# The first expert's token rows by products with 0/1 matrices instead of a trip through memory

## The chip, the cores and the metric

The kernel runs on one core of a Trainium2 chip. The core has a matrix engine (TensorE, PE in the profile; its weight loads are PEld), three elementwise engines (VectorE or DVE, ScalarE or ACT, GpSimd or POOL), a queue engine (SyncE or SP) that here only issues transfers, and 16 DMA engines that move data between the device's memory (HBM) and the core's own memory (SBUF). TensorE writes to eight accumulation banks (PSUM). The engines run their own instruction streams and meet by semaphores. The metric is the device time of one execution in microseconds (us), as the median of several runs.

## The reference

Two layers of a streaming encoder over 256 tokens of width 1024. What matters here is the last sub-layer of the second layer: every token goes to the 2 best of 8 experts, each a gated two-matrix network, and the two results are mixed with softmax weights.

```python
def moe_swiglu(h, w_router, b_router, w_up, w_down):
    t = h.reshape(b_ * s, d)                                   # 256 x 1024
    logits = (t @ w_router).astype(jnp.float32) + b_router     # 256 x 8
    top_vals, top_idx = lax.top_k(logits, TOP_K)               # 2 of 8
    weights = jax.nn.softmax(top_vals, axis=-1)
    combine = jnp.sum(jax.nn.one_hot(top_idx, N_EXPERTS) * weights[..., None], axis=1)
    out = jnp.zeros_like(t)
    for e in range(N_EXPERTS):                                 # w_up[e]: 1024 x 7168, w_down[e]: 3584 x 1024
        out = out + combine[:, e:e + 1] * swiglu(t, w_up[e], w_down[e])
    return out.reshape(b_, s, d)
```

All inputs are 32-bit floats. The expert weights are 8 x 44 MB, read once each.

## The kernel before

The program is written out by hand engine by engine; the order in the code of an engine is the order in which it runs. The first 740 us are the dense layers. Then comes the expert part.

**The router.** After the last layer norm, `hs` holds the 256 rows that the experts read, as 2 tiles of 128 tokens. TensorE turns them (L763), multiplies them with the router's matrix and turns the logits back (L808). VectorE adds the bias (L1996), finds the two largest of eight (L2000 to L2006), and writes `mask2`, a 0/1 matrix of token by expert (L2007), which raises `rank_in`. TensorE multiplies `mask2` with a strictly triangular matrix of ones (L1144 to L1148, the bank `rank`): that gives `place`, each token's rank among the tokens of an expert. VectorE copies it out (L2011), works out a slot number for each of a token's two picks (L2023 to L2040, `slot_of`; expert 0 has slots 0 to 127, expert 1 the next 128, and so on), and then the softmax weights and a list for experts with more than 128 rows (to L2054).

**The rows' way to an expert.** GpSimd scatters the token rows into the array `slots` in HBM by `slot_of` (four indirect transfers, L2225, semaphore `slots_in`). SyncE waits for all of them and reads the 128 rows of the first expert back into `tok` (`slot_rows(0)`, L670, semaphore `rows_in`). TensorE turns `tok` into two banks (`rows_T`, L1156), ScalarE copies each bank to `heT_hi` (L1468, a rounded high part), VectorE subtracts to get `heT_lo` (`tokens_lo`, L2019), and the item loop begins. For the later experts the same reading and turning (L1167) is done inside the item before.

**The item loop.** An item is one expert: 14 units of up weights and 7 of down weights, each 2 MB, in a ring of three places. Each unit has two halves, the pieces. For every piece ScalarE makes a high part `w_hi` (L1482; L1463 for the first two pieces) and VectorE a rest `w_lo` (`rest`, L1599); TensorE then does 12 products of 128x512 for an up piece (L751 to L753: rest with high rows, high with low rows, high with high). A unit's place in the ring is free once both of its rests are made, and then SyncE fetches the unit three further on. There are three piece buffers, so piece n's high part waits until TensorE is through piece n-3.

SyncE's queue around the change, in the kernel before: units 0 to 2 of the first expert, the wait for `slots_in`, `slot_rows(0)`, units 3 to 6, each when the place is free, then `next_rows(0)` (the rows of the second expert, when `tok` is read), and units 7 on.

VectorE's queue: the layer norm's last steps (L1649, L1650), the rests of pieces 0 and 1, the router's steps, the slots, the weights, `tokens_lo` twice, the item loop.

Of the kernel before, what the change touches and what calls it, by code (L numbers as in the profile page):

```python
# [240 lines left out]
class Steps:  # L241
# [19 lines left out]
SEMS = (  # L261
    "consts_in ident_in positions_in x_in c_in convw_in abw_in gates_in sinks_in bias_in gdnw_in ln_in gnw_in ret_in router_in late_in "
    "c_act pads_zero angle_ready trig_ready cond_used h_ready norm_in normed mod_ready gate_in gate_exp conv_done q_act k_act v_act squared "
# [8 lines left out]
def trunk(nc, x, c, positions, cond_w, cond_b, ln_w, ln_b, ev_w_in, ev_conv_w, ev_a_log, ev_dt_bias,  # L272
# [9 lines left out]
    with ExitStack() as ctx:  # L282
# [162 lines left out]
        over_hot, over_id = mt(3, NE), mt(3)  # L445
        logit_rows = mt(SEQ)[0:NE]

        TWO_PARTS = ("ffn_up", "od_qk")
# [151 lines left out]
        def _(sp):  # L600
# [75 lines left out]
            for a in range(RING):  # L676
                slot_read(sp, last_in[a])
                expert_unit(0, a, a)
            sp.wait_ge(S["slots_in"], 16 * 2 * NT)
            slot_rows(0)  # L680
            for a in range(RING, N_UNITS + 1):
                split(sp, "w_lo", 0, 2 * (a - RING) + 2)
                expert_unit(a // N_UNITS, a % N_UNITS, a)
                if a == 2 * RING:
                    next_rows(0)
            with sp.Fori(1, NE) as it:
# [25 lines left out]
        def _(pe):  # L712
# [445 lines left out]

            pe.wait_ge(S["rows_in"], 16)
            turn_tokens(lambda half: to_fill(pe, "rows_T", half))  # L1160

            def item(it, late=0):
# [25 lines left out]
                for i in range(N_DOWN):  # L1188
                    item_taken(pe, it, "act_T", i)
                    for half in range(2):  # L1190
                        w = piece(N_UP + i, half, lambda a: a.rearrange("p (k n) -> p k n", n=D))
                        for h, (bank, full) in enumerate(outs):
                            for k in range(2):
                                ch = 4 * i + 2 * half + k
                                last = three(bank[:], (eT_hi[:, ch], eT_lo[:, ch]),
                                             [a[:, k, h * 512:(h + 1) * 512] for a in w],
                                             ch == 0, ch == 4 * N_DOWN - 1)
                            if half and i == N_DOWN - 1:
                                last.then_inc(full, 1)
                        if half == 0:  # L1200
                            last.then_inc(S["piece_used"], 1)
                            if i == 0:
                                act_turn(N_PAIRS - 1)
                            if i == 1:

                                pe.wait_ge(S["rows_in"], it * 16 + 32)
                                turn_tokens(lambda part: item_to_fill(pe, it, "rows_T", part))
                        elif i < N_DOWN - 1:
                            last.then_inc(S["down_units"], 1)
# [311 lines left out]
        def _(dve):  # L1521
# [468 lines left out]
            stage_end(2, lambda t: residual(1, 2, lambda t, half: ("od_out", t, half), t), 1, 3)  # L1990
            for n in range(2):
                rest(0, n, 0, n)

            dve.wait_ge(S["late_in"], 16)
# [12 lines left out]
            tt(mask2, eq1, eq2, ALU.add).then_inc(S["rank_in"], 1)  # L2007
            tt(e12, m2, m1, ALU.subtract).then_inc(S["route_in"], 1)

            bank, free = filled(dve, "rank")  # L2010
# [4 lines left out]
            def tokens_lo(half, bank_free_, count):  # L2015
# [3 lines left out]
                tt(heT_lo[:, to], heads(bank), heT_hi[:, to].bitcast(F32), ALU.subtract).then_inc(free, 1)  # L2019

            V.wait()

# [31 lines left out]
            nc.vector.tensor_copy(over_int[0:1, 0:3], over_id[0:1, :]).then_inc(S["over_ready"], 1)  # L2054
            for half in range(2):
                tokens_lo(half, filled(dve, "rows_T", half), 1 + half)

# [196 lines left out]
```

## Time and profile before

| | us |
|---|---|
| median of three runs | 1795.37 (1793.43 to 1796.3) |
| span of the profiled execution, first to last instruction | 1792.2 |
| TensorE busy | 1618.9 (90%) |
| VectorE busy | 1278.1 (71%) |
| ScalarE busy | 1036.0 (58%) |
| mean granted TensorE clock (1 is full speed) | 0.951 |

The profile is of one execution, and of that only the span is on record, not its own device time; the three runs lie 1.2 to 4.1 us above the span. In the rows below times count from the span's start. The expert part runs from 740 us to the end. "Idle before <- releaser" in a row is how long the engine had stood still before this instruction and whose work ended that. A number in front of a row is a start, and a length stands behind it.

### The profile page before, as it was taken

How to read it: one execution, taken by the hardware profiler on the slowest of the kernel's cores; microseconds unless marked ns; L12 is line 12 of the kernel's file. 1: busy time of each engine (PE TensorE's matmuls, PEld its weight loads, DVE VectorE, ACT ScalarE, POOL GpSimd, SP SyncE). 2: the span in 40 equal slices, each digit the busy share in tenths (PEclk: the TensorE clock that was granted, in tenths of full speed). 3: DMA queues.
4: the chain of work that ended last, by engine and by line, in shares of the span. 5: the costliest groups of instructions: out<-in, count | busy, mean ns of one | idle time of the engine just before them, and what ended most of it. 6: DMA issues, size and time to landing. Idle time of an engine off the chain costs nothing.

```text
span 1792.2 us, 21770 instructions
## 1 busy us (share of the span) xinstructions
PE 1618.9 (90%) x7776; PEld 1296.2 (72%) x7776; DVE 1278.1 (71%) x1145; ACT 1036.0 (58%) x895; POOL 108.7 (6%) x88
## 2 busy tenths in 40 slices
PE   3888996999969999659999999999999999999992
PEld 1774765877857777448878878788788787887881
DVE  1275546555466665749888889788888888898885
ACT  1332223444434544347777777777777777777773
POOL 0431310010001001100000000000000000000000
PEclk8888998999989999769999999999999999999996
DMA  9347895955436444459999999999999999999993
GB/s 331 115 164 288 300 323 171 321 172 188 156 126 198 147 145 161 164 197 381 366 375 376 371 366 371 364 372 362 376 383 364 366 373 373 361 369 369 381 365 109
DMA packets 235672, 517.88 MB, mean 289 GB/s; under 512 B 9000, under 2 KB 41024, under 8 KB 235520
## 3 DMA queue, kind: packets, MB, share of 16 engines
q1 hardware_dynamic: 229472, 494.62, 76.0%
q10 hardware_dynamic: 3136, 12.32, 1.9%
q0 software_dynamic: 3008, 10.20, 1.9%
q8 instruction: 35, 0.57, 0.1%
q14 instruction: 21, 0.17, 0.0%
HBM read 509.77 MB, written 13.63 MB: 292 GB/s over the span
## 4 chain that ended last, share of the span: by engine, by line
PE 84%; DVE 7%; issue 3%; ACT 3%; DMA 2%; ACTq 0%; POOL 0%; SPq 0%; DVEq 0%; POOLq 0%
PE bank L751 25%; PE bank L753 24%; PE bank L752 24%; PE bank L730 2%; PE bank L914 2%; DMA ring<-in_cond_w 2%; PE bank L1167 1%; PE bank L746 1%; DVE w_lo L1599 1%; ACT w_hi L1482 1%; DVE small L1634 1%; DVE hs L1628 1%; PE bank L1156 1%; PE bank L763 0%; ACT w_part L1268 0%
## 5 line engine op out<-in xcount | busy, mean ns | idle before, releaser
L1599 DVE TENSOR_TENSOR w_lo<-ring,w_hi 128x2048 fp32r<-128x2048 f32 x338 | 769.8, 2291 | 138.4 <-ACT w_hi L1482 137.6
L1482 ACT ACTIVATE w_hi<-ring 128x2048 fp32r<-128x2048 f32 x336 | 643.1, 1917 | 189.6 <-PE bank L753 184.6
L751 PE MATMUL bank<-w_lo,heT_hi 128*128 128x512 f32 x896 | 358.2, 400 | 15.0 <-DVE w_lo L1599 13.1
L753 PE MATMUL bank<-w_hi,heT_hi 128*128 128x512 f32 x896 | 353.0, 394 | 0.0
L752 PE MATMUL bank<-w_hi,heT_lo 128*128 128x512 f32 x896 | 352.5, 393 | 0.0
L1588 DVE TENSOR_TENSOR w_part<-ring,w_part 128x1024 fp32r<-128x1024 f32 x148 | 182.9, 1242 | 222.9 <-ACT w_part L1268 222.3
L1268 ACT ACTIVATE w_part<-ring 128x1024 fp32r<-128x1024 f32 (+1 forms) x162 | 169.1, 1049 | 254.2 <-PE bank L753 249.5
L751 PEld LDWEIGHTS bank<-w_lo,heT_hi 128*128 128x128 f32 x896 | 170.4, 190 | 53.2 <-DVE w_lo L1599 16.9
L753 PEld LDWEIGHTS bank<-w_hi,heT_hi 128*128 128x128 f32 x896 | 170.2, 190 | 36.8
L752 PEld LDWEIGHTS bank<-w_hi,heT_lo 128*128 128x128 f32 x896 | 170.5, 190 | 34.4
L751 PE MATMUL bank<-w_part,hT_hi 128*128 128x512 f32 (+1 forms) x448 | 178.9, 399 | 14.4 <-DVE w_part L1588 14.4
L751 PE MATMUL bank<-w_lo,eT_hi 128*128 128x512 f32 x448 | 175.7, 392 | 0.0
L752 PE MATMUL bank<-w_part,hT_lo 128*128 128x512 f32 (+1 forms) x448 | 175.2, 391 | 0.0
L753 PE MATMUL bank<-w_part,hT_hi 128*128 128x512 f32 (+1 forms) x448 | 174.9, 390 | 0.0
L753 PE MATMUL bank<-w_hi,eT_hi 128*128 128x512 f32 x448 | 174.7, 390 | 0.0
L752 PE MATMUL bank<-w_hi,eT_lo 128*128 128x512 f32 x448 | 174.5, 390 | 0.0
L751 PEld LDWEIGHTS bank<-w_part,hT_hi 128*128 128x128 f32 x448 | 85.7, 191 | 35.0 <-issue 11.8
L753 PEld LDWEIGHTS bank<-w_part,hT_hi 128*128 128x128 f32 x448 | 85.5, 191 | 17.7
L752 PEld LDWEIGHTS bank<-w_part,hT_lo 128*128 128x128 f32 x448 | 85.7, 191 | 17.4 <-issue 0.7
L753 PEld LDWEIGHTS bank<-w_hi,eT_hi 128*128 128x128 f32 x448 | 84.1, 188 | 17.6
L752 PEld LDWEIGHTS bank<-w_hi,eT_lo 128*128 128x128 f32 x448 | 84.1, 188 | 17.2
L751 PEld LDWEIGHTS bank<-w_lo,eT_hi 128*128 128x128 f32 x448 | 84.1, 188 | 17.1
(327 smaller groups left out, 1562.9 us busy)
## 6 DMA issues: line engine op xcount, KB each, us to landing
ring<-in_moe_w_up SPq DMA_DIRECT2D x226, 1024.0 KB, 7.1
ring<-in_moe_w_down SPq DMA_DIRECT2D x112, 1024.0 KB, 6.4
ring<-in_cond_w SPq DMA_DIRECT2D x24, 2048.0 KB, 9.1
ring<-in_ffn_w_up SPq DMA_DIRECT2D x22, 1024.0 KB, 8.1
ring<-in_od_w_in SPq DMA_DIRECT2D x8, 2048.0 KB, 7.7
ring<-in_ev_w_in SPq DMA_DIRECT2D x5, 2048.0 KB, 12.4
ring<-in_ffn_w_down SPq DMA_DIRECT2D x5, 2048.0 KB, 7.6
ring<-in_od_w_in SPq DMA_DIRECT2D x8, 1024.0 KB, 8.1
```

The costliest lines, as they stand in the source:

```text
L730: last = mm(bank[32 * j:32 * j + 32, :], zc[:, k, 31 - col:63 - col], w[:, k], start=(l, u) == COND_BATCHES[b][0] and k < 4, stop=False)
L746: mm(bank[:], cond_row[:, col:col + 1].broadcast_to([P, P]), acc[:, b % 2], start=True, stop=True) \
L751: mm(bank, lhs[0], rhs[1], start=start, stop=False)
L752: mm(bank, lhs[1], rhs[0], start=False, stop=False)
L753: return mm(bank, lhs[0], rhs[0], start=False, stop=stop)
L914: last = mm(bank[:, h * P:(h + 1) * P], lhs[:, n], rhs[:, n], start=True, stop=True)
L1156: last = nc.tensor.transpose(bank[:, j * P:(j + 1) * P], tok[:, k * P:(k + 1) * P], ident)
L1167: last = nc.tensor.transpose(bank[:, j * P:(j + 1) * P], e_a[:, j * P:(j + 1) * P], ident)
L1268: f(part_buffer(key, 0), slot_part(act, key), ACT.Copy).then_inc(S["w_hi"], 1)
L1482: f(w_hi[:, (n + 2 * late) % 3], w[:, half * PIECE:(half + 1) * PIECE], ACT.Copy) \
L1588: tt(part_buffer(key, 1), slot_part(dve, key), part_buffer(key, 0).bitcast(F32), ALU.subtract).then_inc(S["w_lo"], 1)
L1599: tt(w_lo[:, buf], at, w_hi[:, buf].bitcast(F32), ALU.subtract).then_inc(S["w_lo"], 1)
```

## The change

For the first expert the rows come straight out of `hs`. VectorE builds `first_hot` from the ranks, for each of the two token tiles a 128x128 matrix that has a 1 where a token has picked expert 0 and its rank is the column's number. TensorE multiplies it with the token rows, 16 products of 128x128 into the two `rows_T` banks, which gives the expert's rows already turned. `slot_rows(0)` is gone, and the wait for the scatter stands in front of the read for the second expert. The slot numbers, and with them the scatter, move behind `tokens_lo`. The rests of pieces 0 and 1 move: the first behind the router's steps, the second behind `first_hot`.

```diff
@@ SyncE
             for a in range(RING):
                 slot_read(sp, last_in[a])
                 expert_unit(0, a, a)
-            sp.wait_ge(S["slots_in"], 16 * 2 * NT)
-            slot_rows(0)
             for a in range(RING, N_UNITS + 1):
                 split(sp, "w_lo", 0, 2 * (a - RING) + 2)
                 expert_unit(a // N_UNITS, a % N_UNITS, a)
                 if a == 2 * RING:
+                    sp.wait_ge(S["slots_in"], 16 * 2 * NT)
                     next_rows(0)
@@ TensorE
-            pe.wait_ge(S["rows_in"], 16)
-            turn_tokens(lambda half: to_fill(pe, "rows_T", half))
+            pe.wait_ge(S["hot_ready"], 1)
+            for half in range(2):
+                bank, full = to_fill(pe, "rows_T", half)
+                for j in range(4):
+                    k = 4 * half + j
+                    for t in range(NT):
+                        last = mm(bank[:, j * P:(j + 1) * P], hs[:, t, k * P:(k + 1) * P], first_hot[:, t],
+                                  start=(t == 0), stop=(t == NT - 1))
+                last.then_inc(full, 1)
...
-                                pe.wait_ge(S["rows_in"], it * 16 + 32)
+                                pe.wait_ge(S["rows_in"], it * 16 + 16)
@@ VectorE
             stage_end(2, lambda t: residual(1, 2, lambda t, half: ("od_out", t, half), t), 1, 3)
-            for n in range(2):
-                rest(0, n, 0, n)
-
             dve.wait_ge(S["late_in"], 16)
...
             tt(mask2, eq1, eq2, ALU.add).then_inc(S["rank_in"], 1)
             tt(e12, m2, m1, ALU.subtract).then_inc(S["route_in"], 1)
+            rest(0, 0, 0, 0)
...
+            V.wait()
+            for t in range(NT):
+                last = ts(first_hot[:, t], iota, place[:, t, 0:1], mask2[:, t, 0:1], ALU.is_equal, ALU.mult)
+                if t < NT - 1:
+                    V.do(last)
+            last.then_inc(S["hot_ready"], 1)
+            rest(0, 1, 0, 1)
+            for half in range(2):
+                tokens_lo(half, filled(dve, "rows_T", half), 1 + half)
+            dve.wait_ge(S["hot_ready"], 1)
             V.wait()

             V.do(ts(past, place, float(P), None, ALU.is_ge))
...
             nc.vector.tensor_copy(over_int[0:1, 0:3], over_id[0:1, :]).then_inc(S["over_ready"], 1)
-            for half in range(2):
-                tokens_lo(half, filled(dve, "rows_T", half), 1 + half)
```

The order of instructions shows the moves (`[waits ...]` are the semaphores that an instruction waits for; line numbers after the change are 1 to 15 higher). VectorE from the layer norm's end to the router's first steps, before: the two rests (L1599) stand ahead of the logits (L1996).

```order
L1649 TENSOR_TENSOR xs<-xs,ln 128x1024 [waits normed,ln_in]
L1650 TENSOR_TENSOR xs<-xs,ln 128x1024 [waits dve_step]
L1599 TENSOR_TENSOR w_lo<-ring,w_hi 128x2048 [waits w_hi,ln_done]
L1599 TENSOR_TENSOR w_lo<-ring,w_hi 128x2048 [waits w_hi]
L1996 TENSOR_TENSOR mod<-bank,mod 128x16 [waits bank_full0,late_in]
L2000 TENSOR_REDUCE mod<-mod 128x2 [waits bank_free0]
```

VectorE after the change, from `mask2` (L2011) to the first step of the slots (L2038); rests are L1606, `first_hot` L2028, `tokens_lo` L2024.

```order
L2011 TENSOR_TENSOR mod<-mod 128x16 [waits dve_step]
L2012 TENSOR_TENSOR mod<-mod 128x2
L1606 TENSOR_TENSOR w_lo<-ring,w_hi 128x2048 [waits w_hi]
L2016 COPY mod<-bank 128x16 [waits bank_full1]
L2017 COPY mod<-bank 128x8
L2028 TENSOR_SCALAR mod<-mod 128x128 [waits dve_step,bank_free1]
L2028 TENSOR_SCALAR mod<-mod 128x128
L1606 TENSOR_TENSOR w_lo<-ring,w_hi 128x2048 [waits w_hi]
L2024 TENSOR_TENSOR heT_lo<-bank,heT_hi 128x512 [waits tok_hi,bank_full2]
L2024 TENSOR_TENSOR heT_lo<-bank,heT_hi 128x512 [waits tok_hi,bank_full3]
L2038 TENSOR_SCALAR mod<-mod 128x16 [waits dve_step,hot_ready]
```

Both rests now stand behind the routing, and the low halves of the first expert's rows stand ahead of the slots instead of behind everything. TensorE between the rank products and the item loop, before:

```order
L1148 MATMUL bank<-mod,cst 128x8
L1156 MATMUL bank<-cst,arena 128x128 [waits bank_free2,rows_in]
L1156 MATMUL bank<-cst,arena 128x128 x3
L1156 MATMUL bank<-cst,arena 128x128 [waits bank_free3]
L1156 MATMUL bank<-cst,arena 128x128 x3
```

And after:

```order
L1148 MATMUL bank<-mod,cst 128x8
L1165 MATMUL bank<-mod,hs 128x128 [waits bank_free2,hot_ready]
L1165 MATMUL bank<-mod,hs 128x128 x7
L1165 MATMUL bank<-mod,hs 128x128 [waits bank_free3]
L1165 MATMUL bank<-mod,hs 128x128 x7
```

Eight turns that waited for rows from memory (`rows_in`) have become sixteen products that wait for VectorE (`hot_ready`).

## Rows read from the trace of the kernel before

**Rows 1.** The page's chain that ended last: shares of the span by engine.

```profile
PE 84%; DVE 7%; issue 3%; ACT 3%; DMA 2%; ACTq 0%; POOL 0%; SPq 0%; DVEq 0%; POOLq 0%
```

**Rows 2.** Waits, 790 to 1755 us: total us, times, longest.

```profile
ACT w_hi L1482 <- DMA ring<-in_moe_w_up: 4.9, 4, 1.8
...
PE bank L751 <- DVE w_lo L1599: 13.1, 7, 2.0
```

**Rows 3.** The chain in order of time, 770 to 781 us: start, length, what.

```profile
773.09 4.00 DMA slots<-hs,slot_of
777.11 3.37 DMA arena<-slots
```

**Rows 4.** VectorE in order of time: start, us, line, operation, [idle before <- releaser].

```profile
754.20 1.23 DVE L1650 TENSOR_TENSOR xs<-xs,ln 128x1024 f32<-128x1024 f32 x1
...
758.02 2.29 DVE L1599 TENSOR_TENSOR w_lo<-ring,w_hi 128x2048 fp32r<-128x2048 f32 x1 [0.27 <-ACT w_hi L1463]
760.23 0.17 DVE L1996 TENSOR_TENSOR mod<-bank,mod 128x16 f32<-128x16 f32 x1
...
765.30 0.17 DVE L2011 COPY mod<-bank 128x16 f32<-128x16 f32 x1 [2.34 <-PE bank L1148]
...
765.58 0.18 DVE L2023 TENSOR_SCALAR mod<-mod 128x16 f32<-128x16 f32 x1
...
767.96 0.17 DVE L2040 CAST slot_of<-mod 128x4 int32<-128x4 f32 x1
...
770.17 0.16 DVE L2054 CAST over_int<-mod 1x3 int32<-1x3 f32 x1
782.37 0.69 DVE L2019 TENSOR_TENSOR heT_lo<-bank,heT_hi 128x512 fp32r<-128x512 f32 x1 [12.04 <-ACT heT_hi L1468]
783.22 0.69 DVE L2019 TENSOR_TENSOR heT_lo<-bank,heT_hi 128x512 fp32r<-128x512 f32 x1 [0.16 <-ACT heT_hi L1468]
```

**Rows 5.** TensorE in order of time, the same columns.

```profile
756.25 0.29 PE L808 MATMUL bank<-cst,mod 8*128 8x8 f32 x2 [0.47 <-ACT mod L1250]
762.98 0.57 PE L1144 MATMUL bank<-mod 128*128 128x8 f32 x2 [6.45 <-issue]
...
780.52 1.97 PE L1156 MATMUL bank<-cst,arena 128*128 128x128 f32 x8 [15.26 <-DMA arena<-slots]
784.37 0.79 PE L751 MATMUL bank<-w_lo,heT_hi 128*128 128x512 f32 x1 [1.89 <-DVE heT_lo L2019]
...
789.51 0.39 PE L751 MATMUL bank<-w_lo,heT_hi 128*128 128x512 f32 x1
...
792.26 0.39 PE L751 MATMUL bank<-w_lo,heT_hi 128*128 128x512 f32 x1
```

**Rows 6.** ScalarE in order of time, the same columns.

```profile
781.67 0.60 ACT L1468 ACTIVATE heT_hi<-bank 128x512 fp32r<-128x512 f32 x1 [18.48 <-PE bank L1156]
...
783.14 1.28 ACT L1482 ACT_TABLE_LOAD   x1
784.43 1.91 ACT L1482 ACTIVATE w_hi<-ring 128x2048 fp32r<-128x2048 f32 x1
```

**Rows 7.** SyncE's queue in order of time, the same columns.

```profile
777.50 28.48 SPq L659 DMA_DIRECT2D ring<-in_moe_w_up  x8
806.02 0.50 SPq L670 DMA_DIRECT2D arena<-slots  x1
```

**Rows 8.** Windows: busy us (count) by engine, then TensorE clock, DMA share, GB/s.

```profile
780.00:785.00 5.00, 2.60 (x10) 2.10 (x11) 1.38 (x2) 3.05 (x4) 0.00 (x0) 0.50 1.03 383
...
789.00:789.50 0.50, 0.50 (x3) 0.37 (x2) 0.00 (x0) 0.00 (x0) 0.00 (x0) 0.69 0.00 0
...
815.00:820.00 5.00, 5.00 (x24) 4.14 (x23) 4.15 (x3) 4.26 (x3) 0.00 (x0) 1.00 1.05 388
```

**Rows 9.** Groups by shape: x count | total busy us, mean ns of one.

```profile
L914 PE MATMUL bank<-arena 128*128 128x128 f32 x256 | 30.4, 277 | 0.0
```

**Rows 10.** The same view for VectorE.

```profile
L1545 DVE TENSOR_SCALAR arena<-cst,small 128x136 f32<-128x136 f32 x2 | 0.5, 286 | 0.0
```

More of the change, by code:

```diff
@@ L261 @@
 SEMS = (
-    "consts_in ident_in positions_in x_in c_in convw_in abw_in gates_in sinks_in bias_in gdnw_in ln_in gnw_in ret_in router_in late_in "
+    "hot_ready consts_in ident_in positions_in x_in c_in convw_in abw_in gates_in sinks_in bias_in gdnw_in ln_in gnw_in ret_in router_in late_in "
     "c_act pads_zero angle_ready trig_ready cond_used h_ready norm_in normed mod_ready gate_in gate_exp conv_done q_act k_act v_act squared "
@@ L446, in trunk @@
         logit_rows = mt(SEQ)[0:NE]
+        first_hot = mt(NT, P)
         TWO_PARTS = ("ffn_up", "od_qk")
```

## The prediction

> **What bounds the kernel now.** I read the page's chain first, then the waits of the expert stage, then the chain and the engines' timelines around its start. The chain that ended last is 84% TensorE [rows 1], so time goes away where TensorE starts sooner or stands still less. Inside the expert stage it hardly stands still: from 790 to 1755 us it waited 13.1 us in all for a rest, in 7 pieces [rows 2]. The stage runs at TensorE's pace, and its end moves with its start. The start is another matter. The rank products begin at 762.98 and the next work of TensorE is at 780.52, after 15.26 us of idling that ended with rows from memory [rows 5]. In that gap the chain runs through VectorE's slot numbers (to 768.13 [rows 4]), then GpSimd's scatter, whose last transfer landed at 773.09 + 4.00 = 777.09, then the read of the first expert's rows, 3.37 us [rows 3]. Then come eight turns, the split into high and low rows, and the first weight product at 784.37 [rows 5]. Ahead of the gap, VectorE finished the layer norm at 754.20 + 1.23 = 755.43 and began the logits only at 760.23, because two rests of 2.29 us stand between [rows 4]; the router's bank had been full at 756.25 + 0.29 = 756.54 [rows 5].
>
> **The change, step by step.** I follow one chain to the first weight product and give each event its new time.
>
> *Logits to rank.* With the rests out of the way the logits begin when their bank is full, at 756.6 instead of 760.23: 3.6 us. The rank products follow 762.98 - 760.23 = 2.75 us later, at 759.35, and VectorE reads the rank bank 765.30 - 762.98 = 2.32 us after that, at 761.67 [rows 4, 5].
>
> *The first rest.* It costs nothing where it stands now: before, VectorE idled 2.34 us for the rank bank [rows 4], and the rest takes 2.29. If the rank products ran at full clock that cover would shrink, and the rest would hold the chain for up to about 1 us.
>
> *The 0/1 matrices.* Rank copies take 765.58 - 765.30 = 0.28 us [rows 4]. Then there are two new VectorE instructions of 128 columns. Their form isn't in the trace; the nearest is a one-scalar operation of 136 columns at 286 ns [rows 10], from above, and the 16-column ones at 0.18 us [rows 4] from below. I take the upper: 0.57 us. `first_hot` stands at 761.67 + 0.28 + 0.57 = 762.5, and TensorE starts at 762.6.
>
> *The sixteen products.* A 128x128 product of 32-bit floats is in the trace at full clock only: 30.4 / 256 = 0.119 us [rows 9]. Around 780 the granted clock was 0.50 [rows 8], the lower of its two levels (1.2 of 2.4 GHz), where eight turns of the same size took 1.97 us, 0.246 each [rows 5], and twice 0.119 is 0.238. So 0.24 each, 1.92 us for a half of eight. The bounds are 0.12 (full clock) and, if accumulating pairs with token rows as weights went no better than two such products one after another, 0.48; nothing in the trace points to the latter. They can't cost less than nothing: sixteen products stand where eight turns stood, and both are counted in the times here. Before, ScalarE's copy started 781.67 - 780.52 = 1.15 us after four turns began, 0.17 more than their length [rows 5, 6]. The first half is therefore copied at 762.6 + 1.92 + 0.17 = 764.7, the second at 766.6.
>
> *The second rest* runs on VectorE from 762.5 to 764.8, under the products: free, as the first low half can't start before 764.7 + 0.70 = 765.4 (782.37 - 781.67 = 0.70 [rows 4, 6]).
>
> *The low halves and the start.* The second low half starts at 766.6 + 0.70 = 767.3, and the first weight product 784.37 - 783.22 = 1.15 us after it [rows 4, 5]: 768.45. Before it was 784.37. **The start moves by 15.9 us.** Of that 3.6 come from the logits and the other 12.3 from the trip through memory, less the new work.
>
> *What is late next.* The slot numbers, the softmax weights and the overflow list, 765.58 to 770.17 + 0.16 = 770.33, 4.75 us in all [rows 4], now stand between `tokens_lo` and the item loop, so on VectorE in front of the rest of piece 2. The low half ends at 768.0, this chain at 772.75, the rest at 775.05. ScalarE has the high part ready sooner: its table load began at 783.14, right behind the last row copy, and the high part ended at 784.43 + 1.91 = 786.34, 3.2 us later [rows 6]; the last row copy now ends at 766.6 + 0.6 = 767.2, so the high part at 770.4. TensorE needs piece 2 after two pieces, which took 792.26 - 784.37 = 7.89 us [rows 5]: at 776.3. The chain is covered with 1.3 us to spare. Without that cover (both pieces at full clock, 2 x 2.75 = 5.5 us, from 792.26 - 789.51 [rows 5]) TensorE would wait about 1.1 us.
>
> *SyncE's queue.* Unit 3 no longer waits for the scatter: it went out at 777.50 [rows 7] and will go out at about 764.8, when the second rest ends, earlier against TensorE's start than needed for piece 6. Behind unit 6 SyncE now also waits for the scatter; units 7 and on and the second expert's rows are queued behind it. It came to that place at 806.02 [rows 7], so now near 790. The slot numbers come at 768.0 + (768.13 - 765.58) = 770.55, and the scatter landed 777.09 - 768.13 = 8.96 us after them [rows 3, 4]: at 779.5, over 10 us ahead. No cost.
>
> *Sum.* -15.9 us on the profiled span: 1792.2 becomes 1776.3. The three runs have their median 3.2 us above that span, so 1795.4 - 15.9 = **1779.5**.
>
> A rule that speaks against the change: the Trainium skill, SBUF — State Buffer, section "Who interferes with whom", says that a VectorE instruction with two SBUF inputs contends with a GpSimd instruction that reads SBUF, so the scatter, which ran while VectorE stood idle, would now meet rests of that kind. By it each of the four scatter instructions might stand behind one rest of 2.29 us, 9.2 us in all, and the sum would still be 1779.5, since over 10 us are spare; no row of this case shows the two together, so it only lends a mechanism to the slower rival below.
>
> **Rivals.** *The clock rises sooner.* In the kernel before, the granted clock went from 0.50 to full inside 789.0 to 789.5 [rows 8], 4.9 us after the first weight product and with 15 us of idling before. Now TensorE has work with short gaps from the router on. At full clock the products take 0.95 a half, the start comes 2 us sooner, and the first piece takes 2.75 instead of 789.51 - 784.37 = 5.14 us; piece 2 then waits 1.1. Together 2.0 + 2.4 - 1.1 = 3.3 more: 1776.2. Against it: gaps of 759.35 - 756.54 = 2.8 us behind the router's last turns and of 2 us ahead of the items remain, and the eight turns before the items left the clock at 0.50 [rows 8].
>
> *The weight stream gives part back.* In the steady stage the DMA share is 1.05 at 388 GB/s [rows 8], so the DMA engines have little to spare, and ScalarE waited for weights four times [rows 2]. The scatter's 2.1 MB (each of 256 rows of 4 KB twice) moved while nothing else did; now its tail may fall on unit 4. If all of it came out of the stream, 2.1 MB / 388 GB/s = 5.4 us are lost: 1784.9. Against it: by the times above it lands at 779.5, and unit 4 goes out only after the rest of piece 3, near 778.
>
> *It does not move the end.* If the weight stream set the stage's end and kept its times, the sooner start would only be waited off: 1795.4. Against it, the 13.1 us of waits in 965.
>
> *Slower: SyncE stands at the scatter.* Behind unit 6 all weights now wait for the scatter. If GpSimd were held up by VectorE's rests for more than some 10 us, each further microsecond stops the ring; it is slower than before once the scatter takes over 8.96 + 10.3 + 15.9 = 35 us, and at 45 us the time is 1805. Four instructions would each have to be held by several rests; after the first pieces VectorE pauses between rests.
>
> **How the numbers follow.** The forecast has 0.68, the sooner clock 0.15, the stream 0.10, no effect 0.03, the slower rival 0.04. The forecast's own range is 1777 to 1782: the runs of before spread 3 us. The range of 1775.5 to 1783.5 takes in the sooner clock and products at 0.48 (+3.8 us), and leaves out most of the stream's case and the last two, under 0.2. Some 0.2%, 3.6 us, can be told from no change. Faster 0.93, same 0.03, slower 0.04.
>
> **What would show it.** Right: the logits start near 756.6; the first of sixteen products near 762.6, and they take about 3.8 us; the first weight product stands near 768.5; TensorE has no wait at piece 2; unit 3 goes out near 765; SyncE doesn't stop for `slots_in`; the stage from the first weight product to the last is as long as before. Wrong: products that take 7 us, a wait for the rest of piece 2 beyond 1 us, a hole in the DMA share behind unit 6, or an expert stage that became longer by what the start gained.

## The result and the profile after

The changed kernel takes 1784.8 us, the median of four runs (1784.2 to 1786.3), against 1794.4 (1793.2 to 1796.3) for the kernel before beside it: a ratio of 0.9946 with the interval [0.9932, 0.9961]. It is faster by 9.6 us. The forecast was 1779.5, a gain of 15.9: the direction holds, and the time lies 1.3 us above the upper end of the range. So some 6 us of the expected gain are missing, and this part looks for them.

The profiled execution of after has a span of 1784.5 us. In it the router's last turn (L808) stands at 758.34, in that of before at 756.25 [rows 5]. This 2.1 us, for which the spans differ by 7.7 and not by 9.8, arises in the first 43 us of the program, long before anything that the change touches. I therefore compare distances from that turn, in three stretches:

| | before | after | difference |
|---|---|---|---|
| router's last turn to expert 0's first weight product | 28.12 | 15.07 | -13.05 |
| from there to expert 1's first weight product | 121.25 | 122.67 | +1.42 |
| from there to the end of the span | 886.58 | 888.42 | +1.84 |
| sum | 1035.95 | 1026.16 | -9.79 |

The sum agrees with the medians' 9.6, though each column is one execution. Each row of the table holds a part of what is missing: 2.85 us of the start that did not come, and 1.4 and 1.8 given back later.

TensorE of after in order of time (start, us, engine and line, operation, idle before and its releaser), which answers to [rows 5]:

```profile
758.34 0.29 PE L808 MATMUL bank<-cst,mod 8*128 8x8 f32 x2 [0.47 <-ACT mod L1257]
761.53 0.57 PE L1144 MATMUL bank<-mod 128*128 128x8 f32 x2 [2.90 <-issue]
...
764.78 6.73 PE L1165 MATMUL bank<-mod,hs 128*128 128x128 f32 x32 [0.98 <-DVE mod L2028]
773.41 0.49 PE L751 MATMUL bank<-w_lo,heT_hi 128*128 128x512 f32 x1 [1.89 <-DVE heT_lo L2024]
```

The rank products now follow the turn after 761.53 - 758.34 = 3.19 us, where it was 6.73. The sixteen new products (L1165) stand as 32 records and take 6.73 us. VectorE of after beside it, which answers to [rows 4]:

```profile
758.76 0.18 DVE L2000 TENSOR_TENSOR mod<-bank,mod 128x16 f32<-128x16 f32 x1 [1.21 <-PE bank L808]
...
761.41 2.29 DVE L1606 TENSOR_TENSOR w_lo<-ring,w_hi 128x2048 fp32r<-128x2048 f32 x1
763.84 0.17 DVE L2016 COPY mod<-bank 128x16 f32<-128x16 f32 x1
...
764.12 0.61 DVE L2028 TENSOR_SCALAR mod<-mod 128x128 f32<-128x128 f32 x2
764.64 2.29 DVE L1606 TENSOR_TENSOR w_lo<-ring,w_hi 128x2048 fp32r<-128x2048 f32 x1
769.30 0.69 DVE L2024 TENSOR_TENSOR heT_lo<-bank,heT_hi 128x512 fp32r<-128x512 f32 x1 [2.38 <-ACT heT_hi L1475]
772.25 0.69 DVE L2024 TENSOR_TENSOR heT_lo<-bank,heT_hi 128x512 fp32r<-128x512 f32 x1 [2.26 <-ACT heT_hi L1475]
...
775.24 0.17 DVE L2055 CAST slot_of<-mod 128x4 int32<-128x4 f32 x1
...
777.65 4.65 DVE L1606 TENSOR_TENSOR w_lo<-ring,w_hi 128x2048 fp32r<-128x2048 f32 x2
```

Both moved rests lie in idle time. Ahead of each low half VectorE waits over 2 us, through ScalarE for the products. The slot numbers come at 775.24, and GpSimd's scatter runs behind them:

```profile
776.39 1.07 POOL L2238 DMA_INDIRECT slots<-hs,slot_of  x1 [17.42 <-DVE slot_of L2055]
777.76 3.06 POOL L2238 DMA_INDIRECT slots<-hs,slot_of  x1 [0.30 <-issue]
781.13 2.01 POOL L2238 DMA_INDIRECT slots<-hs,slot_of  x1 [0.30 <-issue]
783.45 0.97 POOL L2238 DMA_INDIRECT slots<-hs,slot_of  x1 [0.30 <-issue]
```

Before, the same four took 1.07, 1.01, 0.98 and 0.98 us; the second and the last:

```profile
770.49 1.01 POOL L2225 DMA_INDIRECT slots<-hs,slot_of  x1 [0.30 <-issue]
...
773.09 0.98 POOL L2225 DMA_INDIRECT slots<-hs,slot_of  x1 [0.31 <-issue]
```

Now the second and third are two to three times as long, and behind the router's turn the last ends 8.3 us later than before (784.42 - 758.34 = 26.08, against 774.07 - 756.25 = 17.82). ScalarE then waits for weights; some of its rows, with the idle time in brackets:

```profile
793.70 3.72 ACT L1489 ACTIVATE w_hi<-ring 128x2048 fp32r<-128x2048 f32 x2 [0.62 <-DMA ring<-in_moe_w_up]
800.54 3.72 ACT L1489 ACTIVATE w_hi<-ring 128x2048 fp32r<-128x2048 f32 x2 [3.12 <-DMA ring<-in_moe_w_up]
...
812.59 3.73 ACT L1489 ACTIVATE w_hi<-ring 128x2048 fp32r<-128x2048 f32 x2 [2.77 <-DMA ring<-in_moe_w_up]
```

There are seven such waits between 793 and 835 us, 10.4 us together; in the same part of before there was one of 1.09. They reach TensorE: inside the first item of before it has no wait, in after it waits three times for a rest (at 798.0, 804.8 and 816.9), the longest time here:

```profile
804.84 0.50 PE L751 MATMUL bank<-w_lo,heT_hi 128*128 128x512 f32 x1 [0.53 <-DVE w_lo L1606]
```

The waits of after from 790 to 1755 us (total, times, longest), against 4.9 and 13.1 in [rows 2]:

```profile
PE bank L751 <- DVE w_lo L1606: 14.2, 10, 2.0
ACT w_hi L1489 <- DMA ring<-in_moe_w_up: 12.7, 9, 3.1
```

The third part sits at the starts of later items. There TensorE waits some 2 us for the rest of an item's third piece, in before and after alike; the first such wait of after:

```profile
901.29 0.39 PE L753 MATMUL bank<-w_hi,heT_hi 128*128 128x512 f32 x1
903.64 0.51 PE L751 MATMUL bank<-w_lo,heT_hi 128*128 128x512 f32 x1 [1.96 <-DVE w_lo L1606]
```

What differs is what follows. A window of after behind it (busy us and count of PE, PEld, DVE, ACT, POOL, then granted clock, DMA share, GB/s):

```profile
904.00:907.40 3.40, 3.40 (x10) 2.62 (x9) 2.39 (x2) 2.75 (x3) 0.00 (x0) 0.50 0.82 278
```

and of before, behind the start of its third expert:

```profile
1035.10:1038.50 3.40, 3.40 (x9) 2.65 (x8) 2.39 (x2) 2.12 (x2) 0.00 (x0) 0.50 0.79 246
```

Granted clock 0.50 is the lower level, 1.2 of 2.4 GHz. Such a stretch lasts 3.4 us. The piece behind the wait then takes 4.45 us instead of 2.86, and the whole expert 122.3 to 122.4 us instead of 120.9 to 121.0, so a stretch costs about 1.5. Before had four of them (at 1035, 1158, 1400 and 1523 us), after has five (at 904, 1027, 1150, 1392 and 1515).

### The profile page after: what moved, and what is told of

It reads as the page before. It is cut to its first block, busy times and chain, and to the rows that moved or that the text cites. A ratio compares the mean times of both kernels' runs of the same rounds, so it can differ in the third digit from the quotient of the medians.

```text
span 1784.5 us, 21820 instructions
## 1 busy us (share of the span) xinstructions
PE 1626.8 (91%) x7800; PEld 1301.5 (73%) x7800; DVE 1278.2 (72%) x1147; ACT 1036.7 (58%) x895; POOL 111.8 (6%) x88
## 4 chain that ended last, share of the span: by engine, by line
PE 83%; DVE 8%; DMA 3%; ACT 3%; issue 3%; ACTq 0%; SPq 0%; DVEq 0%; POOL 0%; POOLq 0%
PE bank L751 24%; PE bank L753 24%; PE bank L752 24%; PE bank L730 2%; PE bank L914 2%; DMA ring<-in_cond_w 2%; PE bank L1174 1%; DVE w_lo L1606 1%; DMA ring<-in_moe_w_up 1%; PE bank L746 1%; ACT w_hi L1489 1%; DVE small L1641 1%; DVE hs L1635 1%; PE bank L763 0%; ACT w_part L1275 0%
## 5 line engine op out<-in xcount | busy, mean ns | idle before, releaser
L1606 DVE TENSOR_TENSOR w_lo<-ring,w_hi 128x2048 fp32r<-128x2048 f32 x338 | 769.5, 2291 | 136.5 <-ACT w_hi L1489 136.1
```

Of the source, the lines that this page charges most:

```text
L1606: tt(w_lo[:, buf], at, w_hi[:, buf].bitcast(F32), ALU.subtract).then_inc(S["w_lo"], 1)
```

## The experiments

Three distances, as in the table above, are read from the profiled execution of every kernel; the last column counts the stretches at half clock behind item starts, from the second expert on. The time of before beside them was 1794.0 to 1795.6 us. The runs of one kernel lie up to 6 us apart, those of rests_only 9, and picks_first has three at 1780.2 to 1780.8 and three at 1783.4 to 1785.0. A difference of 2 or 3 us between two medians is therefore weak by itself, and the distances carry the argument.

| | median us (range) | ratio to before | to first weight product | to expert 1 | to the end | half clock |
|---|---|---|---|---|---|---|
| before | 1794.4 | | 28.12 | 121.25 | 886.58 | 4 |
| after | 1784.8 (1784.2 to 1786.3) | 0.9946 [0.9932, 0.9961] | 15.07 | 122.67 | 888.42 | 5 |
| one_tile | 1780.5 (1779.8 to 1782.2) | 0.9925 [0.9910, 0.9939] | 12.28 | 122.34 | 886.45 | 4 |
| no_scatter | 1780.8 (1780.2 to 1783.7) | 0.9922 [0.9910, 0.9935] | 15.10 | 120.57 | 887.55 | 4 |
| picks_first | 1782.1 (1780.2 to 1785.0) | 0.9934 [0.9923, 0.9946] | 15.09 | 120.56 | 887.20 | 4 |
| rests_back | 1786.9 (1786.3 to 1787.3) | 0.9957 [0.9943, 0.9972] | 18.58 | 122.67 | 888.35 | 5 |
| rests_only | 1792.7 (1788.2 to 1797.6) | 0.9986 [0.9975, 0.9998] | 26.12 | 121.61 | 884.77 | 2 |
| split_rows | 1780.7 (1779.6 to 1785.2) | 0.9922 [0.9910, 0.9934] | 14.62 | 120.83 | 888.18 | 5 |
| warm_start | 1776.0 (1772.5 to 1777.4) | 0.9892 [0.9875, 0.9908] | 13.22 | 119.22 | 887.84 | 5 |
| fill_boundary | 1776.5 (1774.6 to 1780.3) | 0.9907 [0.9890, 0.9924] | 14.71 | 122.11 | 881.54 | 0 |
| both | 1771.7 (1770.0 to 1775.4) | 0.9869 [0.9852, 0.9885] | 14.24 | 120.51 | 881.67 | 0 |

### Half of the products (one_tile)

```diff
-                    for t in range(NT):
-                        last = mm(bank[:, j * P:(j + 1) * P], hs[:, t, k * P:(k + 1) * P], first_hot[:, t],
-                                  start=(t == 0), stop=(t == NT - 1))
+                    last = mm(bank[:, j * P:(j + 1) * P], hs[:, 0, k * P:(k + 1) * P], first_hot[:, 0],
+                              start=True, stop=True)
```

> The changed kernel with the products of the first token tile alone, eight in place of sixteen; the rows of the second tile are left out of the first expert's input. Theory (a product of 32-bit floats is two passes of 0.21 us at half clock, so sixteen cost 6.7 us and not the 3.8 of the prediction): the eight take 3.4 us, the first weight product stands 3.3 us sooner behind the router's last turn (15.07 us in the changed kernel, so 11.7), and the time falls by about 3 us. Rival (the pairs that add up in one bank are what is slow, a second product waiting for the first): eight single products take 2 us or less and the start comes 4.7 us or more sooner.

TensorE of this kernel:

```profile
763.58 3.79 PE L1164 MATMUL bank<-mod,hs 128*128 128x128 f32 x16 [0.98 <-DVE mod L2027]
```

Eight products fewer are sixteen records and 6.73 - 3.79 = 2.94 us fewer, and the first weight product comes 2.79 sooner behind the router's turn. So the products are on the path with nearly their whole length, and one costs 0.37 to 0.42 us here. The median falls by 4.3 us; in the profiled execution another 2.0 lie behind the start of expert 1, where it has one stretch at half clock less. The scatter's second and third instructions are as long here as in after (3.07 and 1.95 us), and the first item takes 122.34 us, nearly as long as there.

### No scatter (no_scatter)

```diff
-            for t in range(NT):
-                for i in range(2):
-                    pool.indirect_dma_start(slots, pick(i, t), hs[:, t], None, bounds_check=N_BLOCKS * P - 1) \
-                        .then_inc(S["slots_in"], 16)
...
-                    sp.wait_ge(S["slots_in"], 16 * 2 * NT)
+                    sp.wait_ge(S["slots_out"], 16 * FILLS)
```

> The changed kernel without the four scatters of token rows and without the wait for them; the later experts read what else lies in the slots, so their rows are left out. Theory (the scatter's 2.1 MB came late, met the weights of units 4 and on, and ScalarE waited for weights): from the first weight product to the first of the second expert it takes 121.2 us or less, as in the kernel before, where the changed kernel took 122.67; the waits for weights on ScalarE between 790 and 830 us vanish; the time falls by 1.5 to 2.5 us. Rival (the weight ring starts with too little in hand because TensorE starts sooner after the preloads): the waits stay and the time is within 0.5 us of the changed kernel.

The start stays (15.10), and the first item shrinks from 122.67 to 120.57 us. Of ScalarE's seven waits for weights one is left:

```profile
809.98 1.92 ACT L1489 ACTIVATE w_hi<-ring 128x2048 fp32r<-128x2048 f32 x1 [1.18 <-DMA ring<-in_moe_w_up]
```

TensorE's three waits in this item are gone too. Where the scatter stands now it costs the first item 2.1 us. It does so through the weights: 2.1 MB more pass the same DMA engines after the item has begun. The median falls by 4.0 us; the distances show 2.9 of it, 0.9 of them behind the first item, where this kernel has one stretch at half clock less.

### The slot numbers ahead of the low halves (picks_first)

```diff
-            for half in range(2):
-                tokens_lo(half, filled(dve, "rows_T", half), 1 + half)
             dve.wait_ge(S["hot_ready"], 1)
...
             nc.vector.tensor_copy(slot_of[:].rearrange("p (i t) -> p i t", i=2), slot_f).then_inc(S["picks_ready"], 1)
+            for half in range(2):
+                tokens_lo(half, filled(dve, "rows_T", half), 1 + half)
```

> The changed kernel with the slot numbers worked out on VectorE ahead of the first expert's low rows instead of behind them, in the idle time behind the second rest; the softmax weights and the overflow list stay behind. Theory of the late scatter: the slot numbers come about 6 us sooner, near 6 us ahead of the rest of piece 2, the four scatter instructions take about 1 us each since no rest runs beside them, the scatter lands before unit 4 is asked for, and the time falls by 1.5 to 2.5 us; the first weight product moves by under 0.3 us. Rival (the scatter's place doesn't matter): within 0.5 us of the changed kernel.

The slot numbers fill VectorE's idle time under the products. GpSimd's scatter and VectorE's next rest:

```profile
767.57 1.07 POOL L2238 DMA_INDIRECT slots<-hs,slot_of  x1 [11.42 <-DVE slot_of L2053]
768.94 1.01 POOL L2238 DMA_INDIRECT slots<-hs,slot_of  x1 [0.30 <-issue]
770.26 0.98 POOL L2238 DMA_INDIRECT slots<-hs,slot_of  x1 [0.30 <-issue]
771.54 0.98 POOL L2238 DMA_INDIRECT slots<-hs,slot_of  x1 [0.31 <-issue]
```

```profile
766.42 0.17 DVE L2053 CAST slot_of<-mod 128x4 int32<-128x4 f32 x1
...
772.64 2.29 DVE L1606 TENSOR_TENSOR w_lo<-ring,w_hi 128x2048 fp32r<-128x2048 f32 x1
```

All four are short again, and the last has ended at 772.52 before the rest begins. The start is where it was (15.09), the first item takes 120.56 us, as long as without any scatter, and the median falls by 2.7 (the intervals of the two ratios overlap). TensorE has no wait in the first item; beside this kernel, after falls behind at its three waits, by 0.6, 1.4 and 2.1 us behind each, and nowhere else in the item. So not the scatter itself but its late place took the 2.1 us, and that place followed from the order on VectorE.

### The two rests back in front of the router (rests_back)

```diff
+            for n in range(2):
+                rest(0, n, 0, n)
             dve.wait_ge(S["late_in"], 16)
...
-            rest(0, 0, 0, 0)
...
-            rest(0, 1, 0, 1)
```

> The changed kernel with the two weight rests back ahead of the router's steps, all else as changed. Theory (the prediction's 3.6 us for the logits stand): the first weight product stands 3.6 us later behind the router's last turn, 18.7 in place of 15.07, and the time rises by 3.6 us. Rival (the rests fill time that is idle in either place, for VectorE waits for the products anyway): a rise of 1 us or less.

The first weight product comes 3.51 us later behind the router's turn, and the other two stretches do not change (122.67 and 888.35). The move of the rests is worth the 3.6 us that the prediction gave it. The median rises by only 2.1; the medians carry the spread of the program's first 740 us as well, and the missing 1.4 us stay open.

### The rests moved alone, in the kernel before (rests_only)

```diff
-            for n in range(2):
-                rest(0, n, 0, n)
...
+            rest(0, 0, 0, 0)
...
+            rest(0, 1, 0, 1)
             for half in range(2):
                 tokens_lo(half, filled(dve, "rows_T", half), 1 + half)
```

> The kernel before with nothing but the two rests moved: the first behind the router's steps, the second behind the slots and the overflow list; the trip through memory stays. Theory (logits begin when the router's bank is full): the first weight product stands 24.6 us behind the router's last turn in place of 28.12, and the time falls by 3.5 us. Rival (the gain of the rests only comes with the products, since the trip through memory has other slack): no more than 1 us.

The start moves by 2.0 us, not by 3.5. GpSimd shows where the rest of it went; the moved second rest runs on VectorE from 768.05 to 770.32:

```profile
766.91 1.07 POOL L2224 DMA_INDIRECT slots<-hs,slot_of  x1 [8.06 <-DVE slot_of L2038]
768.29 2.92 POOL L2224 DMA_INDIRECT slots<-hs,slot_of  x1 [0.30 <-issue]
```

While rows still go through memory the scatter is on the path, and a rest beside it makes one instruction 1.9 us longer. The median falls by 1.9, with runs from 1788 to 1798, at the edge of what can be told from no change.

### Products of one record each (split_rows)

```diff
+                    f(hs_parts[0], hs[:], ACT.Copy).then_inc(S["hs_hi_in"], 1)
...
+            tt(hs_parts[1], hs[:], hs_parts[0].bitcast(F32), ALU.subtract).then_inc(S["hs_lo_in"], 1)
...
+            for name, rows in zip(("rows_T", "rows_L"), hs_parts):
...
+                            last = mm(bank[:, j * P:(j + 1) * P], rows[:, t, k * P:(k + 1) * P],
+                                      first_hot[:, t], start=(t == 0), stop=(t == NT - 1))
```

`hs` is split into a rounded high part and a low part first, as the weights are, and both are multiplied in the rounded format, 16 products each.

> The changed kernel with the rows split first: ScalarE rounds the 256 token rows to the high format in idle time, VectorE makes the rest under the rank products, TensorE multiplies both with the 0/1 matrices in the rounded format, 32 products, and ScalarE copies high and low out; the slot numbers stand ahead of the two weight rests. Theory (one pass per product where the 32-bit product has two, 0.107 us each at half clock, as the 128x256 products of the router at 0.213): the 32 products take 3.4 us in place of 6.7, the first weight product stands about 11.2 us behind the router's last turn in place of 15.07, the first expert takes 120.6 us as with the slots ahead, and the time is near 1779. Rival (narrow products in the rounded format run at a quarter of the rate): 32 products take 13.7 us, the start comes later than in the changed kernel, and the time is near 1790.

TensorE of this kernel:

```profile
765.52 3.67 PE L1172 MATMUL bank<-eT_hi,w_hi 128*128 128x128 f32 x16 [0.98 <-DVE eT_hi L2040]
768.99 3.62 PE L1172 MATMUL bank<-eT_hi,w_lo 128*128 128x128 f32 x16
```

Twice as many products of one record each take 0.22 us apiece, 7.1 in all: no less than the 32 records of after. The theory (3.4 us) fell, and so did its rival (13.7). At half clock the records of both kernels start 0.213 us apart; the whole of after is shorter, 6.73, because its last four records ran at full clock. What a record costs in this place doesn't depend on the format, nor, from 8 to 128, on its columns: the rank products (L1144 to L1148), two records each with 8 columns, also stand 0.42 to 0.43 us apart (761.53, 761.95, 762.37 and so on in after). A cost by record that these columns don't change looks like the weight load of 128 columns, which each record has; no run varied that load, so this stays an inference. The median is 4.2 us below after, though only 0.5 come from the start: here the slot numbers stand sooner (767.88) and the first item takes 120.83 us. The profiled execution took 1784.7 us, far above that median, and its three distances are 2.5 us shorter than after's.

### TensorE kept busy ahead of the items (warm_start)

```diff
+            def idle_work(bank, n):
+                for _ in range(n):
+                    mm(bank[:], yT_hi[:, 0, 0:P], yT_hi[:, 2:4].rearrange("p a s -> p (a s)"), start=True, stop=True)
...
-            turn(4, h_ready(3), BY_TILE)
+            turn(4, h_ready(3), BY_TILE, {0: 28, 1: 11})
+            idle_work(to_fill(pe, "routerT")[0], 7)
...
+            idle_work(bank, 10)
...
+            idle_work(to_fill(pe, "rows_T", 0)[0], 3)
...
+            idle_work(banks[fills["routerT",][0]], 7)
```

The kernel is picks_first with products whose results nobody reads, put where TensorE idles: in the last turns, ahead of the rank products, ahead of the sixteen products and ahead of the items.

> The kernel with the slot numbers ahead (picks_first), and TensorE given idle products of 128x512 where it stands still from the last dense layer to the first expert: 28 and 11 around the last turns, 7 ahead of the router, 10 ahead of the rank products, 3 ahead of the sixteen products, 7 ahead of the items; their results are never read. Theory (the sixteen products cost 6.7 us and not 3.4 because the granted clock is the lower one there): the clock stays at full through the stage, the sixteen products take 3.4 us, the rank products 1.1, the first weight product stands 10 to 11 us behind the router's last turn in place of 15.09, and the time falls 5 to 8 us below picks_first. Rival (the products are held by reading their operands and not by the clock): products stay near 6 us whatever the clock, and the time stays within 2 us of picks_first.

TensorE of this kernel:

```profile
761.58 3.84 PE L1174 MATMUL bank<-mod,hs 128*128 128x128 f32 x32 [0.99 <-DVE mod L2038]
```

A window of it over the first of these products (columns as above):

```profile
761.00:764.00 3.00, 2.42 (x21) 2.42 (x22) 3.00 (x7) 0.34 (x1) 0.00 (x0) 1.00 0.02 5
```

and one of after over the same products:

```profile
764.00:768.00 4.00, 3.22 (x15) 3.22 (x16) 2.89 (x5) 0.00 (x0) 0.00 (x0) 0.50 0.03 5
```

At a granted clock of 1.00 the sixteen products take 3.84 us, 0.24 each: the number that the prediction had, at the other level. The start comes 1.9 us sooner than in picks_first, not the full 2.9, and stands at 13.2 and not at the expected 10 to 11, because VectorE's rest and slot numbers now end last. The first item also gains (119.22), since it begins at full clock. The median falls by 6.1. The three distances show 2.6 of it; another 2.4 lie ahead of them, where the granted clock is 1.00 too: from the last product of the dense layers to the router's last turn it takes 18.7 us, in picks_first 21.1.

### Eight idle products ahead of each third piece (fill_boundary)

```diff
                     for half in range(2):
+                        if u == 1 and half == 0:
+                            for _ in range(8):
+                                mm(bank[:], heT_hi[:, 0], heT_hi[:, 0:4].rearrange("p a s -> p (a s)"),
+                                   start=True, stop=True)
```

Also on picks_first. The products stand where TensorE waits for the rest of an item's third piece, in a bank that the real products then overwrite.

> picks_first with eight idle products of 128x512 in each item ahead of its third piece, where TensorE waits about 2 us for the rest of that piece from the second item on; their results are overwritten. Theory (what is left of the difference between the profiles of before and after is how often the granted clock fell to the lower level behind such a wait, 4 times before and 5 after, about 1.6 us each): the stretch from the second expert's first weight product to the end, 886.6 in the kernel before, 888.4 in the changed one and 887.2 in picks_first, falls by 5 to 8 us, no half clock is left in it, and the runs spread less. Rival (the wait is what costs and the clock falls for nothing): the eight products delay each item by up to 1.8 us and the time rises.

TensorE of this kernel at the start of expert 1:

```profile
896.48 0.39 PE L753 MATMUL bank<-w_hi,heT_hi 128*128 128x512 f32 x1
896.70 1.98 PE L1188 MATMUL bank<-heT_hi 128*128 128x512 f32 x8
898.82 0.50 PE L751 MATMUL bank<-w_lo,heT_hi 128*128 128x512 f32 x1
```

and a window of it right behind:

```profile
900.00:910.00 10.00, 10.00 (x47) 7.97 (x46) 8.91 (x6) 8.11 (x6) 0.00 (x0) 1.00 0.95 337
```

The wait of 1.96 us in after has become 1.98 us of products, and the third piece begins 898.82 - 896.48 = 2.34 us behind the last product of the second, in after 903.64 - 901.29 = 2.35. No item start is followed by half clock any more, and from expert 1's first product to the end it takes 881.54 us instead of 887.20. That is 5.66 for four stretches fewer, 1.4 each, close to the 1.5 read from the experts' lengths. The items' waits themselves cost what they did; what they cost beyond that was the clock. In the first item TensorE does not wait at that place, and there the eight products make it 1.5 us longer (122.11 against 120.56). The median falls by 5.6 from picks_first.

### Both sets of idle products (both)

The diff is that of warm_start and fill_boundary together.

> The changed kernel with the slot numbers ahead of the low halves, and with both sets of idle products: those between the last turn and the first weight product, and the eight ahead of each item's third piece. Theory (two separate losses, each by the clock's half level): the two gains stand at different places and add up. From the router's last turn to expert 0's first weight product 13.2 us as with the first set alone, some 121 to expert 1's, 881.5 from there to the end as with the second set alone, and the time falls below each of the two, to about 1770 us (1767 to 1773). Rival (with the clock kept, the weights' transfers or VectorE's rests set the pace of the expert stage): the gains overlap, 1775 to 1777, with ScalarE's or TensorE's waits in the expert stage longer by what the clock gave.

The gains nearly add up: 1771.7 us is 10.4 below picks_first, where the two sets alone gave 6.1 and 5.6. It is 13.1 below after and 24.0 below before. The end stretch is that of fill_boundary (881.67), and the median is where the theory had it. The start came out 1.0 us later than in warm_start, and TensorE and a window of this kernel show why:

```profile
764.17 5.36 PE L1174 MATMUL bank<-mod,hs 128*128 128x128 f32 x32 [0.98 <-DVE mod L2042]
```

```profile
764.00:768.00 4.00, 3.83 (x20) 3.83 (x21) 3.79 (x15) 0.22 (x1) 0.00 (x0) 0.58 0.13 16
```

In this execution the granted clock fell under the sixteen products in spite of the idle work (0.58 on the mean of this window), and they took 5.36 us. So that set does not hold the clock in every execution.

## Why the prediction was right or wrong

**The bound: right.** TensorE sets the pace of the expert stage, and its end moves with its start: in rests_back 3.5 us of start came through with both later stretches unchanged.

**Logits and rests: right.** The rank products came 3.54 us sooner behind the turn, both rests lay in idle time, the two new VectorE instructions took 0.61 us (predicted 0.57), and rests_back took the 3.5 us away again.

**The sixteen products: wrong, and the main step that failed.** The prediction had 0.24 us each and 3.84 in all; they took 0.42 and 6.73. I had taken the 256 records of L914 for 256 products [rows 9]. They are 128 products of two records, 32 calls of four in the program, so that 0.119 us was half a product. And I took the eight turns, one record each, for products of the same size. The sign was in the rows: the rank product at L1144 stands as "x2" for one call [rows 5]. With 2 x 0.119 a product costs 0.24 at full clock, which warm_start shows, and twice that, 0.48, as a bound at half, where 0.42 was measured; the upper bound that I named and set aside was the nearer one. The Trainium skill, FP8 and Floating Point Precision, section "TensorE Precision Notes", says that a true 32-bit float product makes four passes through the array; an estimate from it, at one column a cycle as the weight products show it (512 columns in 0.427 us at half clock), is 4 x 128 columns / 1.2 GHz = 0.427 us, and the trace agrees: two records of 0.213. It would not give the 0.43 of the rank products with 8 columns. The term costs 2.9 us.

**Piece 2 and SyncE: right.** TensorE had no wait at piece 2; the rest stood at 777.65, behind the whole chain of slot numbers, and the two pieces ahead took 7.21 us instead of 7.89. SyncE's queue of after (start, length of the group, line):

```profile
766.95 27.37 SPq L660 DMA_DIRECT2D ring<-in_moe_w_up  x8
794.43 1.42 SPq L671 DMA_DIRECT2D arena<-slots  x1
```

Unit 3 went out at 766.95, where it had been 777.50 [rows 7], and the wait for the scatter in front of the second expert's rows stopped nobody.

**"No cost" for the scatter: wrong.** I asked only whether SyncE would wait for it, and put it at 770.55 to 779.5. But the slot numbers stood behind `tokens_lo` and right ahead of the rests of pieces 2 and 3, and two of the four instructions met these; by the prediction's own times the second would already have begun inside the rest of piece 2 (772.75 to 775.05). The long products pushed `slot_of` back further, to 775.24, but they are not the reason: one_tile, without half of them, has the same two long instructions. The lengths follow one pattern in all kernels. In after the second begins at 777.76 inside the rest that ends at 777.65 + 2.29 = 779.94, and ends 0.88 us behind that end. In warm_start the third begins at 769.85 inside a rest that ends at 772.01 and ends 0.85 behind it; the 2.92 us of rests_only end 0.89 behind their rest. An instruction that begins outside such a rest is done in 0.97 to 1.07, also the last one of after at 783.45, though a rest begins 0.27 us later. By the rule quoted in the prediction, from the Trainium skill, SBUF — State Buffer, section "Who interferes with whom", the two contend; the runs now show it and its size, about 2 us for the longest instruction. The delay itself harms nobody; what harms is that 2.1 MB then move beside the weights. This is the rival "the weight stream gives part back", to which I gave 0.10. Its place and mechanism were right, its price too high: 2.1 us (no_scatter, picks_first) against 5.4, for of ScalarE's 10.4 us of waits no more reached TensorE. In warm_start two instructions are long too and ScalarE waits 8.2 us for weights in the first item, but TensorE never does. The 0.7 us that the sooner clock gave the first two pieces make it the +1.4 of the table.

**The clock.** The rival "the clock rises sooner" was half right. Windows of after (columns as above):

```profile
768.00:772.00 4.00, 3.52 (x19) 3.32 (x18) 0.69 (x1) 1.04 (x2) 0.00 (x0) 0.64 0.98 329
772.00:776.00 4.00, 2.59 (x8) 2.09 (x9) 3.33 (x23) 3.35 (x3) 0.00 (x0) 0.79 0.52 197
776.00:780.00 4.00, 4.00 (x16) 3.19 (x15) 3.69 (x11) 1.93 (x2) 3.31 (x2) 0.79 0.32 131
```

The granted clock rose to full at 770.9, under the last of the sixteen products, so all but four of their 32 records ran at 0.50. It was full at the first weight product, fell again behind TensorE's wait of 1.89 us, from 774.3 on, and rose again at 777.7. The first two pieces thus had 3.4 us at half clock where they had 4.9 before, and gained those 0.7 us. What no case of mine held is the loss at item starts. One stretch at half clock more than before accounts for about 1.5 of the +1.8. That these stretches cost this much is shown by fill_boundary. That the change causes the additional one is not: kernels with the same start have four (no_scatter, picks_first), rests_only has two, and each count is from a single execution.

**The sum.** 15.9 - 2.9 - 1.4 - 1.8 = 9.8, against 9.6 measured. That the parts come so close is partly luck, as each is read from one execution. The range held products at 0.48 (1783.3), and of the scatter's case only what a price below 4 us leaves; the products, the scatter and a further loss behind them together lie beyond it.

## What to carry to other kernels

Before a row's time is divided by its count, find out from the program how many records one call leaves, at the clock of the place where the new work will stand. When a transfer moves to a later place, price not only who waits for it but whose bandwidth it takes there: a step without a reader in a hurry still cost 2 us, and moving it under work that idles anyway gave them back. And a short wait of TensorE costs more than its length where the clock falls behind it; filling such waits, at the item starts and ahead of them, with products that nobody reads was here worth as much as the change itself (10.4 us from picks_first to both, 9.6 for the change).

## What the runs showed of the hardware

- A 32-bit product of 128x128 is two records and takes 0.24 us at full clock (3.84 us for sixteen) and 0.43 at half (6.73 us for sixteen, the last four records at full). At half clock a record of 8 columns, or one of 128 in the rounded format, is no shorter: 0.21 us.
- An indirect transfer's instruction on GpSimd that begins while VectorE subtracts two SBUF tiles ends 0.8 to 0.9 us after VectorE's instruction ends (1.8 to 3.1 us in all, twelve instructions in seven kernels); beginning ahead of one, it takes its usual 1.0.
- A wait of about 2 us of TensorE at an item's start was followed, in two to five of seven items, by 3.4 us at 1.2 GHz; eight idle products of 128x512 in its place (1.98 us) were followed by none in any of the seven.
